# Reading the last hidden operand of a down projection from the tile that made it

**Profile.** How to read it: one execution, slowest core, us unless ns; L and a number is a source line. 1 busy time by engine, 2 the same in 40 slices (tenths; PEclk the granted TensorE clock), 3 DMA queues, 4 the chain that set the end, 5 groups by cost and what they waited for, 6 DMA issues and landing times. The chain is left out here.

```text
span 1060.7 us, 12318 instructions; the slowest of 8 cores (1049.3 to 1060.7 us)
## 1 busy us (share of the span) xinstructions
PE 1010.9 (95%) x4620; PEld 828.2 (78%) x4620; DVE 747.2 (70%) x929; ACT 510.9 (48%) x669; POOL 30.2 (3%) x22
## 2 busy tenths in 40 slices
PE   3888999999999999998999999999999999999997
PEld 1767788888888888886888888887778788877785
DVE  5798766766766766663465465878995666799886
ACT  5254444434444434441121123547655556778775
POOL 2000000000000000000000000000030000200000
PEclk9899999999999999999999999999999999999999
DMA  9014555356336434699997976442423335999995
GB/s 281 11 60 139 178 179 172 103 162 190 133 115 199 158 112 146 165 315 295 322 321 229 279 217 197 139 140 94 125 81 120 119 113 167 319 331 334 326 341 172
DMA packets 58355, 201.49 MB, mean 190 GB/s; under 512 B 6456, under 2 KB 6968, under 8 KB 58296
## 3 DMA queue, kind: packets, MB, share of 16 engines
q1 hardware_dynamic: 58296, 200.71, 59.6%
HBM read 159.79 MB, written 40.89 MB: 189 GB/s over the span
## 5 line engine op out<-in xcount | busy, mean ns | idle before, releaser
L1144 PE MATMUL ps<-b_op,w_hi 128*128 128x512 f32 x1232 | 384.1, 393 | 8.9 <-ACT gu L876 2.6
L1144 PEld LDWEIGHTS ps<-b_op,w_hi 128*128 128x128 f32 x1232 | 233.6, 190 | 59.7 <-issue 9.8
L1144 PE MATMUL ps<-b_op,w_lo 128*128 128x512 f32 x616 | 242.0, 393 | 0.0
L1438 PE MATMUL ps<-hid_in,w_hi 128*128 128x512 f32 x616 | 191.0, 392 | 5.4 <-DMA hid_in<-hidden_d 5.1
L1438 PEld LDWEIGHTS ps<-hid_in,w_hi 128*128 128x128 f32 x616 | 116.3, 189 | 30.8 <-issue 5.9
L1144 PEld LDWEIGHTS ps<-b_op,w_lo 128*128 128x128 f32 x616 | 117.0, 190 | 24.7
L1438 PE MATMUL ps<-hid_in,w_lo 128*128 128x512 f32 x308 | 120.6, 392 | 0.0
L813 ACT CAST w_hi<-w_raw 128x1024 fp32r<-128x1024 f32 (+1 forms) x54 | 55.0, 1018 | 116.5 <-PE ps L1144 81.2
L820 DVE TENSOR_TENSOR w_lo<-w_raw,w_hi 128x1024 fp32r<-128x1024 f32 (+1 forms) x54 | 63.8, 1182 | 57.4 <-ACT w_hi L813 57.3
L605 DVE TENSOR_TENSOR w_lo<-w_raw,w_hi 128x1024 fp32r<-128x1024 f32 x43 | 55.6, 1297 | 17.2 <-ACT w_hi L593 16.8
L1438 PEld LDWEIGHTS ps<-hid_in,w_lo 128*128 128x128 f32 x308 | 58.1, 189 | 12.2
(11 more groups left out here) (460 smaller groups left out, 1675.5 us busy)
## 6 DMA issues: line engine op xcount, KB each, us to landing
hidden_d<-store SPq DMA_DIRECT2D x77, 512.0 KB, 6.7
hid_in<-hidden_d SPq DMA_DIRECT2D x77, 512.0 KB, 6.4
w_raw<-w_stream SPq DMA_DIRECT2D x64, 512.0 KB, 7.0
w_raw_last<-w_stream SPq DMA_DIRECT2D x38, 512.0 KB, 17.4
w_raw_late<-w_stream SPq DMA_DIRECT2D x28, 512.0 KB, 17.7
w_raw<-up_stream SPq DMA_DIRECT2D x27, 512.0 KB, 5.4
up_raw<-up_stream SPq DMA_DIRECT2D x17, 512.0 KB, 5.5
xs<-x_t SPq DMA_DIRECT2D x8, 512.0 KB, 10.2
```

What stands on the lines that cost most here:

```text
L1144: mm = nc.tensor.matmul(out_t[:, g * HALF:(g + 1) * HALF], wt[n % SLOTS][:, w], b_op[j][:, hl, k, :], start=(opens and k == 0 and i == 0), ...
L1438: mm = nc.tensor.matmul(down_out(i, m), wt[n % SLOTS][:, w], h[:, hl, :], start=(p == 0 and a == 0), stop=(p == PAIRS - 1 and a == 2), ski ...
```

**Timings so far.**

| what | before |
|---|---|
| time, median of three executions | 1061.26 us |
| the three executions | 1060.58, 1061.26, 1084.64 us |
| span of the profiled execution, slowest core (core 7) | 1060.7 us |
| spans of the eight cores | 1049.3 to 1060.7 us |
| TensorE busy | 1010.9 us (95%) |
| VectorE busy | 747.2 us (70%) |
| ScalarE busy | 510.9 us (48%) |
| DMA queue, share of its 16 engines | 59.6% |
| moved by DMA | 201.49 MB, mean 190 GB/s |

**Reference program.**

```python
def swiglu(h, w_gate, w_up, w_down):
    return (jax.nn.silu(h @ w_gate) * (h @ w_up)) @ w_down
...
  x = x + 0.5 * swiglu(rms_norm(x, ffn1_norm[l]), ffn1_w_gate[l], ffn1_w_up[l], ffn1_w_down[l])
  x = x + hybrid_mixer(rms_norm(x, mix_norm[l]), ...)
  x = x + 0.5 * swiglu(rms_norm(x, ffn2_norm[l]), ffn2_w_gate[l], ffn2_w_up[l], ffn2_w_down[l])
return rms_norm(x, final_norm)
```

**Patch.** The right operand of the last pair for the first down product is neither stored to device memory nor loaded back: TensorE reads it in its `store` tile. The loads of the other right operands are numbered without it, so that each one after it falls into the next earlier `hid_in` tile and waits for one pair less. The seventh and eighth of these loads (k = 6 and 7) are issued with the fourth to sixth, in front of the `raw_b` loads 4 and 5; before, they were issued behind them and behind two stores. The order in which the eleventh load came after the thirteenth goes away. The first residual load waits for the pair that reads the kept tile, and is issued one unit later.

```diff
--- before.py
+++ after.py
@@ -182,6 +182,9 @@
 def store_of(p, j):
 
     return len(STORE_ORDER) * p + STORE_ORDER.index(j)
+
+
+KEPT_HIDDEN, KEPT_STORE = PAIRS - 1, store_of(PAIRS - 1, DOWN_ORDER[0])
 
 
 def raw_places():
@@ -523,7 +526,7 @@
             return 16 * (raw_loaded[u] + count)
 
         def stores_of(i):
-            return len(range(i, len(STORE_ORDER) * PAIRS, STORE_SLOTS))
+            return len([k for k in range(i, len(STORE_ORDER) * PAIRS, STORE_SLOTS) if k != KEPT_STORE])
 
         def loads_before(i):
             if i < UP_RAW:
@@ -1319,6 +1322,8 @@
 
         def sp_store(sp, p, j):
             k = store_of(p, j)
+            if k == KEPT_STORE:
+                return
             sp.wait_ge(f["store_lo"], k + 1)
             sp.dma_start(hidden_d[j - 1, p], store[k % STORE_SLOTS][:].rearrange("p a t -> p (a t)").bitcast(F32)
                          ).then_inc(s_store[k % STORE_SLOTS], 16)
@@ -1412,8 +1417,9 @@
         def down_out(i, m):
             return ps[(2 if i % 2 == 0 else 0) + m // 2][:, m % 2 * HALF:(m % 2 + 1) * HALF]
 
-        def hidden_index(i, p):
-            return PAIRS * i + p
+        def load_of(k):
+
+            return k if k < KEPT_HIDDEN else k - 1
 
         def pe_down(pe):
             for n in range(UP_UNITS, ALL_UNITS):
@@ -1429,9 +1435,13 @@
                         pe.wait_ge(s_xadd, XADDS[i - 2])
                 pe.wait_ge(s_wlo, n + 1)
                 for p in range(2 * u, min(2 * u + 2, PAIRS)):
-                    k = hidden_index(i, p)
-                    pe.wait_ge(s_hid[k % HIDDEN_SLOTS], 16 * (k // HIDDEN_SLOTS + 2))
-                    h = hid_in[k % HIDDEN_SLOTS]
+                    k = PAIRS * i + p
+                    if k == KEPT_HIDDEN:
+                        pe.wait_ge(f["store_lo"], KEPT_STORE + 1)
+                        h = store[KEPT_STORE % STORE_SLOTS]
+                    else:
+                        pe.wait_ge(s_hid[load_of(k) % HIDDEN_SLOTS], 16 * (load_of(k) // HIDDEN_SLOTS + 2))
+                        h = hid_in[load_of(k) % HIDDEN_SLOTS]
                     for m in range(KH):
                         w = slice(p % 2 * HALF + m * P, p % 2 * HALF + (m + 1) * P)
                         for a, (wt, hl) in enumerate(((w_hi, 0), (w_hi, 1), (w_lo, 0))):
@@ -1553,11 +1563,13 @@
             sp.dma_start(tile[:, 0:w], down_stream[quarter][:, u * D:u * D + w]).then_inc(s_down[u], 16)
 
         def sp_hidden(sp, k):
-            if k >= PAIRS * len(DOWN_ORDER):
+            if k >= PAIRS * len(DOWN_ORDER) or k == KEPT_HIDDEN:
                 return
             i, p = divmod(k, PAIRS)
-            if k >= HIDDEN_SLOTS:
-                sp.wait_ge(s_unit, UP_UNITS + k - HIDDEN_SLOTS + 1)
+            load = load_of(k)
+            if load >= HIDDEN_SLOTS:
+                before = load - HIDDEN_SLOTS
+                sp.wait_ge(s_unit, UP_UNITS + before + (1 if before < KEPT_HIDDEN else 2))
             elif k < 2:
                 sp.wait_ge(*done(UNIT_OF[PAIRS - 1, 6]))
             elif k < 5:
@@ -1566,8 +1578,8 @@
                 sp.wait_ge(s_wlo, UP_UNITS)
             stored = store_of(p, DOWN_ORDER[i])
             sp.wait_ge(s_store[stored % STORE_SLOTS], 16 * (stored // STORE_SLOTS + 1))
-            sp.dma_start(hid_in[k % HIDDEN_SLOTS][:].rearrange("p a t -> p (a t)").bitcast(F32),
-                         hidden_d[DOWN_ORDER[i] - 1, p]).then_inc(s_hid[k % HIDDEN_SLOTS], 16)
+            sp.dma_start(hid_in[load % HIDDEN_SLOTS][:].rearrange("p a t -> p (a t)").bitcast(F32),
+                         hidden_d[DOWN_ORDER[i] - 1, p]).then_inc(s_hid[load % HIDDEN_SLOTS], 16)
 
         def sp_down_loads(sp, n):
 
@@ -1586,15 +1598,15 @@
                 sp_down_raw(sp, 0, 5)
                 sp_hidden(sp, 2)
             if n == first + 6:
-                sp_hidden(sp, 3)
-                sp_hidden(sp, 4)
-                sp_hidden(sp, 5)
+                for k in range(3, HIDDEN_SLOTS):
+                    sp_hidden(sp, k)
                 sp_down_raw(sp, 1, 4)
                 sp_down_raw(sp, 1, 5)
 
         def sp_residual(sp, q):
             if q >= 2:
                 waits = range(2, STORE_SLOTS)
+                sp.wait_ge(s_unit, UP_UNITS + KEPT_HIDDEN + 1)
             else:
                 waits = range(2)
                 sp.wait_ge(*made(PAIRS - 1, "t4"))
@@ -1605,9 +1617,8 @@
             sp.dma_start(x[:, d:d + KH, t], x_t[:, d:d + KH, t]).then_inc(s_residual[q], 16)
 
         def sp_down(sp):
-            residual_at = {5: 2, 8: 3, 10: 1, 20: 0}
-            late = hidden_index(0, PAIRS - 1)
-            nxt = 6
+            residual_at = {6: 2, 8: 3, 10: 1, 20: 0}
+            nxt = HIDDEN_SLOTS
             for n in range(UP_UNITS, ALL_UNITS):
                 v = n - UP_UNITS
                 sp_tail(sp, n)
@@ -1621,10 +1632,7 @@
                 i, u = divmod(ahead, DOWN_GROUPS)
                 end = PAIRS * i + min(2 * u + 2, PAIRS)
                 while nxt < end:
-                    if nxt != late:
-                        sp_hidden(sp, nxt)
-                    if nxt == late + 2:
-                        sp_hidden(sp, late)
+                    sp_hidden(sp, nxt)
                     nxt += 1
 
         def qm_out(c):
```

**Effect.** Run time stayed within half a per cent, down by 0.45%.

| what | before | after |
|---|---|---|
| time, median of nine executions each | 1061.73 us | 1056.81 us |
| ratio after to before, 95% interval | | 0.9955 [0.994, 0.997] |
| profiled execution: its time, span of its slowest core | -, 1060.7 us | 1057.26, 1055.5 us |
| mean span of the eight cores | 1056.5 us | 1051.8 us |
| products of the down stage, first to last start, mean of the cores | 215.1 us (211.8 to 217.1) | 209.9 us (209.8 to 209.9) |

The kernel is 4.9 us faster (0.45%), less than the 2% that the chances spoke of, and clear of noise.

A forecast was written before the change was run, and what follows sets the result against it. The prediction took TensorE to bound the kernel where the change acts, stopping in the down stage only for two right-operand loads. Its terms, 3.67 + 1.41 + 1.7 = 6.8 us on core 7, counted as about 6 us, gave 1055.5 us (1051 to 1060.5 us).

The forecast's parts named there:

- the 2% that the chances spoke of: Whole kernel time: faster by over 2% given 0.02, within 2% 0.96, slower by over 2% 0.02.
- the prediction's sum: Down stage on core 7: 3.67 + 1.41 + 1.7 = 6.8 us removed, counted as about 6 us for the kernel.
- its 3.67 us: Down stage, core 7 at 499 us: TensorE's wait for the kept operand's store and load goes, saving 3.67 us.
- a relief at the side: DMA engines, full around the change: 1 MB falling away is some 3 us at 309 GB/s; not in the sum.
- strongest way to the other side: Down stage: full DMA engines serve right and left operands too late, TensorE's wait moves and grows; kernel takes 1063 us.
- The first wait: Down stage, core 7 at 484 us: 1.41 us wait at the seventh load, which the change issues some ten us earlier.
- The third term: Core 7, 499 to 505 us: granted clock 0.72 should stay up without idle time in front, saving 1.7 us.
- The count of about 6 us: Whole kernel: gain cut from core 7's 6.8 us to about 6 us, since another core may end last.

**Why the prediction held, and where its reason failed.**

**The time was right, and the reason for it half right.** 1055.5 us was forecast with 1051 to 1060.5 us; 1056.81 us was measured, 4.9 us less than before (ratio 0.9955 [0.994, 0.997]). In part that is luck: the prediction's sum holds the wait alone, and would have promised most of the gain to a kernel that only reads the tile and leaves the traffic as it was; run so, it gained nothing. The change takes the bytes away together with the wait.

**The main cause is that one wait of TensorE went together with 1.05 MB of traffic, on DMA engines that are full, or nearly, from 455 to 545 us.** The wait is the time gained, and the bytes decide whether it comes back. TensorE's waits in the down stage fell by 3.2 us on the mean of the cores (3.58 to 0.34), and 2.0 us of lower clock behind those waits went with them; together the stage went from 215.1 to 209.9 us. The change drops one store and one load of 512 KB, which at the 320 GB/s that a core moves there is 3.3 us of DMA time, estimated from the traces. Neither half brings the gain by itself: with the wait gone and the traffic left the ratio to before was 1.0002 [0.9981, 1.0023], and with the traffic gone and a longer stop (5.0 to 10.3 us) put back at the same pair it was 1.0036 [1.0013, 1.006]. With both gone, and the two loads that the change issues ahead put back to their old places, it was 0.9948 [0.9926, 0.9969].

**The step that failed: the wait itself was taken for the gain.** The prediction followed one operand through store, queue and load, and put down its 3.67 us as removed, because TensorE would find the tile ready. When only that was done, and TensorE read the tile while store, queue wait and load stayed, no core stopped at that operand any more, and nothing was gained: waits 3.9 us, against 3.6 us before. The stop had moved from the eleventh pair of the down stage to the 20th and 23rd. With that load, which nobody reads, fetching an older operand, so that the queue stood for no store and only the 1 MB was left, the ratio was 1.001 [0.9983, 1.0036] and every core stopped 3.0 to 3.6 us at the 23rd pair. With the queue held about as long as before but the 1 MB gone, two executions took 1059.65 and 1060.25 us (median before on that chip 1065.24 us), and the stage 210.9 us, against 210.3 us with the tile kept and the queue not held. The prediction had the share of the DMA engines, 1.02 and 0.95, and named the 1 MB, but as a relief at the side; without it the wait would have come back.

**Its strongest way to the other side was the right mechanism.** It said that full DMA engines would serve operands needed sooner too late, and that the wait would move and grow. The wait moved as soon as the bytes stayed, to right operands alone, and grew from 3.6 us to 3.9 us (5.0 us with the queue free). In the change as made it did not, since the bytes left with the wait; but the margin is small: the tightest loads, for the 23rd and the 27th pair, land 2.0 and 2.5 us ahead of use on the mean of the cores, and 0.4 and 0.1 us on the worst core of each. The left operands, which the two loads issued ahead were feared to push back, show in no wait after the change.

**The first wait, 1.41 us at the seventh load, was expected to go with the two loads issued ahead.** It did: that load lands 5.2 us or more ahead of use on every core. But the term was sized on core 7, and only one other core had such a stop (0.28 us). With the two loads ahead and nothing else the ratio was 1.0006 [0.9979, 1.0034]; with the kept tile and without them 0.9948 [0.9926, 0.9969]. What they add to the kept tile is 0.4 us of the stage, from stops of 0.6 to 1.3 us on three cores, too little to show in the time.

**The third term, 1.7 us of lower clock behind the stop, held.** The part of the stage that is not wait shrank by 2.0 us on the mean and 2.2 us on core 7, and when idle time was put back into the changed kernel, 7.6 us of it cost 2.3 us more at a lower clock (0.50 in the first 3 us behind a stop). The Trainium skill, "TensorE: Matmul & The Clock Gate", section "HAM oscillation — how this bites in real kernels", describes this: a wait for DMA lets the clock fall, and the next products start at the lower rate. The trace agrees, with products every 0.43 us behind a stop of 8.61 us and every 0.23 us later. Not every stop does it: with the traffic left and the queue free, one core stopped for 3.24 us and its granted clock stayed at 1.00.

**The count of about 6 us was one too many.** The prediction summed its three terms to 6.8 us on core 7 and counted about 6 us for the kernel. On core 7 the sum was close: its stage went from 217.13 to 209.85 us, 7.3 us less. The mean core gained 5.2 us there, the fastest 1.9, since its stop was 1.6 us and its clock did not fall. After the change all stages are equally long, and the slowest core is set by when the stage starts (464.5 to 467.2 us) and by what comes later (373.1 to 378.4 us); from the end of the down stage to the end of the kernel the mean core took 0.5 us more (375.4 to 375.9 us). So what followed did shift with TensorE, nearly.

On the rate: the Trainium skill, "DMA: Bandwidth & Descriptors", section "Specifications", gives a core a limit of about 358 GB/s from device memory. From 455 to 545 us the cores moved 313 to 327 GB/s before and after the change, at a DMA share of 0.97 to 1.00, and the estimate above goes by that.

**What stays open.** The 1 MB seems to cost more than its own 3.3 us. Put back with a standing queue it adds 5.0 us to the stage (215.3 against 210.3 us); put back with a free queue it adds 6.9 us (217.2 us), 4.3 us of waits and 2.6 us of lower clock. These are single profiles on two chips, and in the last one about 1 us of the waits is stops at the 7th pair, some of which show without the traffic too. A hole of about 2.9 us in the DMA engines (a share of 0.81 over 15 us) adds only 0.6 us. So DMA time alone does not explain the size; which loads are behind others may, and this order was not tried. Nor was the `hid_in` tile that the unread load occupies tried apart from its bytes. Holding it can send some loads out one pair later, but loads for the 14th to 17th pair that the held queue sent out later still landed 6.4 us or more ahead of use on the mean; for the others it stays open.

**What to carry to other kernels.**

Where DMA engines are full for tens of microseconds, a wait for one load is the place where the shortage shows, and its length need not be what its removal gains. Ask which bytes go with the wait, and look for the load that will be the next one late. Here the wait taken away without its bytes came back at the 20th and 23rd pair, and taken away with them it stayed away. To know which load is next, set each load's landing against the product that uses it; of the loads behind the eleventh pair, the one for the 23rd was the tightest before the change already (3.6 us).

**What was not expected of the hardware.**

- The cost of the clock did not grow with the stop: the rest of the stage was 1.7 us longer than after the change on a core with a stop of 10.3 us, and 3.0 us longer on one with a stop of 4.0 us. Nor does the length of a stop say whether the clock falls: it stayed at 1.00 on cores with stops of 1.78 and of 3.24 us, and fell to 0.5 behind one of 1.82 us.
- The queue standing 10.9 to 12.5 us, with the DMA engines at 0.81 of 15 us, cost 0.6 us of the stage: the loads sent out after it landed with nearly the same lead (6.4 us against 6.7 us at the 14th pair).
